# Block transposes on VectorE in place of TensorE transposes, and decay sums in six products, in a hybrid encoder layer

### Which function is being tuned?

```python
hn = rmsnorm(x, p['norm_mix_pre']) * (1 + sc1) + sh1
z, xbc, dt, q, k, v, gates = jnp.split(hn @ p['w_in'], IN_SPLITS, axis=-1)
y_ssm, conv_new, h_new = ssm_branch(z, xbc, dt, conv_ctx, h0, p)   # causal conv on x/B/C, chunked scan, grouped norm
y_att = swa(rope(q), rope(k), v, sinks)                            # window of 128, softmax with sinks
g_ssm, g_att = jnp.split(jax.nn.sigmoid(gates), 2, axis=-1)
merged = g_ssm * (y_ssm @ p['w_ssm_out']) + g_att * (y_att @ p['w_att_out'])
x = x + g1 * rmsnorm(merged @ p['w_out'], p['norm_mix_post'])
hn = rmsnorm(x, p['norm_ffn_pre']) * (1 + sc2) + sh2
gate, up = jnp.split(hn @ p['w_ffn_in'], 2, axis=-1)
gate, ffn_new = causal_dwconv(gate, ffn_ctx, ...)                  # width 3, over positions
x = x + g2 * rmsnorm((silu(gate) * up) @ p['w_ffn_out'], p['norm_ffn_post'])
```

### Which lines change?

Six turns move from TensorE to VectorE, which transposes blocks of 32x32; one instruction handles 32 partitions and 3 to 8 tiles. Gates, ups and C are read straight from PSUM, so ScalarE's and VectorE's copies into `ev4` and `c_tok` go, as do ScalarE's read-outs of what TensorE had turned. The scan's output is turned into `y_t` and scaled there. The sums of decays take six products in place of nine. The wait of the third block's product and of the last product is now for VectorE's transposes of the banks that they write.

```diff
+                def turn_keys():
+                    dve.wait_ge(k_ready, 1)
+                    for a in range(4):
+                        for f in range(4):
+                            c = slice(OQ * f, OQ * (f + 1))
+                            ins = dve.transpose(
+                                out=k_t[c].rearrange("p j (n t) -> p n j t", n=KT)[:, :, :, OQ * a:OQ * (a + 1)],
+                                in_=k_sb[OQ * a:OQ * (a + 1), :, 0:KV * HD].rearrange("p n (j d) -> p n j d", j=2)[:, :, :, c])
+                    ins.then_inc(k_turned, 1)
+
+                def turn_c(chunk):
+                    for a in range(OWN_G):
+                        q, bank_ = (0, LO_BANKS[a]) if chunk == OWN_G else (a + 1, LO_BANKS[chunk])
+                        tokens = psum[OQ * q:OQ * (q + 1), bank_, :].rearrange("p (g d) -> p g d", g=4)
+                        for f in range(4):
+                            c = slice(OQ * f, OQ * (f + 1))
+                            g = 4 * (chunk - 2)
+                            ins = dve.transpose(out=raw_ct[c, g:g + 4, OQ * a:OQ * (a + 1)], in_=tokens[:, :, c])
+                    ins.then_inc(c_turned, 1)
+
+                def turn_queries():
+                    heads_of = q_sb.rearrange("p (j d) -> p j d", d=P)
+                    for a in range(1, 4):
+                        for f in range(4):
+                            c = slice(OQ * f, OQ * (f + 1))
+                            ins = dve.transpose(out=q_t[c, :, OQ * a:OQ * (a + 1)], in_=heads_of[OQ * a:OQ * (a + 1), :, c])
+                    ins.then_inc(q_turned, 1)
+
+                turn_keys()
                 dve.wait_ge(own_used, Z_O)
...
                 rotate(q_sb.rearrange("p (h d) -> p h d", d=HD), QH, at[0], at[1], ("p (h d) -> p h d", dict(d=ROT)))
-                dve.tensor_copy(rt[:, 0, 0:1], q_sb[:, 0:1]).then_inc(q_ready, 1)
+                turn_c(2)
+                turn_c(3)
+                turn_queries()
...
                 def turned_y(n):
-                    dve.wait_ge(y_turned, n + 1)
-                    dve.tensor_tensor(y_t[:, 4 * n:4 * n + 4, :],
-                                      psum[:, 3 + n % 2, :].rearrange("p (a b) -> p a b", a=4)[:, :, OQ:],
-                                      bcast(snorm[:, 4 * n:4 * n + 4], OW), ALU.mult).then_inc(y_t_ready, 1)
+                    dve.wait_ge(y_scaled, 2 * n + 2)
+                    tiles = y[:, 512 * n:512 * n + 512].rearrange("p (a f) -> p a f", a=4)
+                    for g in range(OWN_G):
+                        for f in range(4):
+                            ins = dve.transpose(out=y_t[OQ * f:OQ * (f + 1), 4 * n:4 * n + 4, OQ * g:OQ * (g + 1)],
+                                                in_=tiles[OQ * (g + 1):OQ * (g + 2), :, OQ * f:OQ * (f + 1)])
+                    ins.then_inc(y_blocks, 1)
+                    dve.wait_ge(y_blocks, n + 1)
+                    dve.tensor_tensor(y_t[:, 4 * n:4 * n + 4, :], y_t[:, 4 * n:4 * n + 4, :], bcast(snorm[:, 4 * n:4 * n + 4], OW),
+                                      ALU.mult).then_inc(y_t_ready, 1)
...
+                def turn_chunk(b, c, out, done):
+                    n = FFN_TILES[b]
+                    for g in range(OWN_G):
+                        q, bank_ = (0, block_bank(b, g)) if c == OWN_G else (g + 1, block_bank(b, c))
+                        tokens = psum[OQ * q:OQ * (q + 1), bank_, 0:P * n].rearrange("p (a f) -> p a f", a=n)
+                        for f in range(4):
+                            ins = dve.transpose(out=out[OQ * f:OQ * (f + 1), 0:n, OQ * g:OQ * (g + 1)],
+                                                in_=tokens[:, :, OQ * f:OQ * (f + 1)])
+                    ins.then_inc(done, 1)
...
                 for b in range(len(FFN_TILES)):
-                    move_last_chunk(b)
-                    for e in (2 * b, 2 * b + 1):
-                        gate_conv(e)
-                        gate_times_up(e)
-
-                dve.wait_ge(gu_turned, STEPS)
+                    dve.wait_ge(own_used, FIN_O + KB * (b + 1))
+                    for h in range(2):
+                        turn_chunk(b, h, g_raw[h][:, :, FTAPS - 1:], gate_turned)
+                    for h in range(2):
+                        turn_chunk(b, h + 2, up_t[h], up_turned)
+                        gate_conv(2 * b + h)
+                        gate_times_up(2 * b + h)
+
+                dve.wait_ge(row_ready, 8)
...
                 def decay_sums():
-                    for n in range(TT):
-                        out = psum[:, 4, HEADS * n:HEADS * (n + 1)]
-                        after = range(n + 1, TT - 1)
-                        pe.matmul(out, mask_gt, da[:, n, :], start=True, stop=not after)
-                        for m in after:
-                            pe.matmul(out, ones[:], da[:, m, :], start=False, stop=m == TT - 2)
+                    flat = da[:].rearrange("p n h -> p (n h)")
+                    pe.matmul(psum[:, 4, 2 * HEADS:4 * HEADS], mask_gt, flat[:, 2 * HEADS:4 * HEADS], start=True, stop=True)
+                    pe.matmul(psum[:, 4, 0:2 * HEADS], mask_gt, flat[:, 0:2 * HEADS], start=True, stop=False)
+                    pe.matmul(psum[:, 4, 0:HEADS], ones[:], da[:, 2, :], start=False, stop=False)
+                    pe.matmul(psum[:, 4, 0:2 * HEADS], ones[:], flat[:, HEADS:3 * HEADS], start=False, stop=True)
...
-                    if k == 1:
-                        turn_keys()
-                    if k == 2:
-                        turn_c()
-                    if k == 3:
-                        turn_queries(0)
-                    if k == 4:
-                        turn_queries(1)
...
                 for u in range(KB // 2):
                     pair_unit(pe, ATT_O + u, att[:, :, OQ:], u, HI_BANKS, KB)
-                    if u in (1, 3):
-                        turn_y(u - 1)
-                        turn_y(u)
...
                 for b in range(len(FFN_TILES)):
                     if b >= 2:
-                        pe.wait_ge(chunk_act, OWN_G * (b - 1))
-                        pe.wait_ge(chunk_dve, OWN_G * (b - 1))
+                        pe.wait_ge(gate_turned, 2 * (b - 1))
+                        pe.wait_ge(up_turned, 2 * (b - 1))
                     for k in range(KB):
...
                         deep_unit(pe, FIN_O + KB * b + k, hn, k, P * FFN_TILES[b], LO_BANKS if b % 2 == 0 else MID_BANKS, KB)
-                        if b >= 1 and k in (1, 4):
-                            turn_gate_and_up(2 * (b - 1) + (k == 4))
-                pe.wait_ge(chunk_act, OWN_G * 2)
-                pe.wait_ge(chunk_dve, OWN_G * 2)
+                pe.wait_ge(gate_turned, 4)
+                pe.wait_ge(up_turned, 4)
                 for u in range(FT // 2):
                     pe.wait_ge(f_ready, 1 + max(e for e in range(STEPS) if FIRST_TILE[e] <= 2 * u + 1))
                     (pair_unit if u < FT // 2 - 1 else last_unit)(pe, FOUT_O + u, f_t, u, MID_BANKS, FT)
-                    if u in (0, 3):
-                        turn_gate_and_up(STEPS - 2 + (u == 3))
```

More of the change, by code:

```diff
@@ L190, in build @@
         da = sb("da", [P, TT, HEADS])
-        a_exp = sb("a_exp", [P, HEADS])
         decays = sb("decays", [P, (TT + 2) * HEADS])
+        a_exp = decays[:, 0:HEADS]
         w_end = sb("w_end", [P, TT, HEADS])
@@ L222, in build @@
             raw_c = [sb(f"raw_c{n}", [P, TAPS - 1 + WIN], F32, st) for n in range(2)]
-            raw_cc = sb("raw_cc", [P, GROUPS, CB], F32, st)
+            raw_ct = sb("raw_ct", [P, GROUPS, OW], F32, st)
+            raw_cc = raw_ct[:, :, OW - CB:]
             th = [sb(f"th{n}", [P, WIN], F32, st) for n in range(2)]
         sig = sb("sig", [P, 2 * D])
-        sb("conv_rest", [P, 2 * (TAPS - 1 + WIN) + GROUPS * CB + 2 * WIN - 2 * D + 32])
+        sb("conv_rest", [P, 2 * (TAPS - 1 + WIN) + GROUPS * OW + 2 * WIN - 2 * D + 32])
         g_st = ExitStack()
         cv = sb("cv", [P, 2, 3, WIN], F32, g_st)
-        c_tok = cv[:, 1, 0:2, :].rearrange("p q c -> p (q c)")
         x_dt = sb("x_dt", [P, GC], F32, g_st)
@@ L270, in build @@
         ev4 = sb("ev4", [P, 4, 512])
+        up_t = [ev4[:, n, 0:4 * OW].rearrange("p (a t) -> p a t", a=4) for n in range(2)]
         g_last = sb("g_last", [P, FT, FTAPS - 1], F32, top, "right")
@@ L301, in build @@
             "mod_normed dve_s".split())
[L303 to L307, removed]
+        const_set, mask_set, decay_mask, mod_added, zeroed, own_kept, edges_set, q_edge = map(
+            sem, "const_set mask_set decay_mask mod_added zeroed own_kept edges_set q_edge".split())
@@ L308, in build @@
+        (a_used, ada_used, turned, sq_summed, root_spread, kv_done, w_used, dt_done, dt_turned, sfx_done,
+         group_turned, state_done, y_done, scored, p_turned, att_done, row_done, mix_turned, hn_turned,
          own_used, bank_done) = map(
-            sem, "a_used ada_used turned sq_summed root_spread kv_done w_used dt_done dt_turned c_turned sfx_done k_turned q_turned "
```

(115 more changed lines are left out.)

22 lines of the change are left out of this document (9 added, 13 removed).

### What does the profiler show before the change?

How to read it: one execution, slowest core, us unless ns; L and a number is a source line. 1 busy time by engine, 2 the same in 40 slices (tenths; PEclk the granted TensorE clock), 3 DMA queues, 4 the chain that set the end, 5 groups by cost and what they waited for, 6 DMA issues and landing times.

```text
span 492.5 us, 9773 instructions; the slowest of 8 cores (487.2 to 492.5 us)
## 1 busy us (share of the span) xinstructions
PE 481.1 (98%) x4090; PEld 290.8 (59%) x4090; DVE 261.4 (53%) x535; ACT 199.0 (40%) x415; POOL 41.1 (8%) x54
## 2 busy tenths in 40 slices
PE   8899999999999999999999999999999999999994
PEld 3567763343868686877777785435655732334562
DVE  1466638608887777786868866323202501245323
ACT  4354456234564645545354535027021411223221
POOL 1011212000111020201111111000000000000000
PEclk9689999999999999999999999999999999999998
DMA  7999999999725353534427274999999999999930
GB/s 222 331 338 331 338 344 313 327 299 313 294 85 168 118 179 102 179 132 134 188 90 273 86 279 153 308 333 326 344 340 343 315 332 341 321 343 332 347 152 27
DMA packets 21739, 124.62 MB, mean 253 GB/s; under 512 B 2712, under 2 KB 5272, under 8 KB 9152
## 3 DMA queue, kind: packets, MB, share of 16 engines
q1 hardware_dynamic: 21552, 123.92, 74.6%
q10 hardware_dynamic: 144, 0.08, 0.1%
HBM read 122.28 MB, written 1.71 MB: 252 GB/s over the span
## 4 chain that ended last, share of the span: by engine, by line
PE 93%; DVE 3%; ACT 1%; DMA 1%; issue 0%; DVEq 0%; ACTq 0%
PE psum L408 38%; PE psum L397 8%; PE psum L399 8%; PE psum L398 8%; PE psum L1488 3%; PE psum L1521 3%; PE psum L1504 2%; PE psum L1323 2%; PE psum L1343 1%; PE psum L1530 1%; PE psum L1540 1%; PE psum L1350 1%; DMA early<-in_early 1%; PE psum L1699 1%; PE psum L1359 1%; PE psum L1351 1%
## 5 line engine op out<-in xcount | busy, mean ns | idle before, releaser
L397 PE MATMUL psum<-hp_hi,w_hi 128*128 128x512 f32 x168 | 66.7, 397 | 0.0
L399 PE MATMUL psum<-hp_hi,w_lo 128*128 128x512 f32 x168 | 65.7, 391 | 0.0
L398 PE MATMUL psum<-hp_lo,w_hi 128*128 128x512 f32 x168 | 65.6, 390 | 0.0
L974 DVE SCALAR_TENSOR_TENSOR cv<-raw_c,consts,cv 128x512 f32<-128x512 f32 x72 | 62.2, 864 | 2.6
L408 PE MATMUL psum<-raw_w,own 128*32 128x512 f32 x480 | 53.5, 594 | 0.0
L408 PE MATMUL psum<-raw_w,hn 128*32 128x512 f32 (+1 forms) x384 | 39.8, 567 | 0.0
L397 PEld LDWEIGHTS psum<-hp_hi,w_hi 128*128 128x128 f32 x168 | 31.6, 188 | 6.8 <-issue 0.8
L399 PEld LDWEIGHTS psum<-hp_hi,w_lo 128*128 128x128 f32 x168 | 31.5, 188 | 6.7
L398 PEld LDWEIGHTS psum<-hp_lo,w_hi 128*128 128x128 f32 x168 | 31.6, 188 | 6.1
L379 DVE TENSOR_TENSOR w_lo<-raw_w,w_hi 128x1024 fp32r<-128x1024 f32 (+1 forms) x29 | 34.2, 1182 | 0.0
L408 PEld LDWEIGHTS psum<-raw_w,own 128*32 128x32 f32 x480 | 14.7, 110 | 31.7 <-issue 31.4
(11 more groups left out here) (284 smaller groups left out, 784.1 us busy)
## 6 DMA issues: line engine op xcount, KB each, us to landing
raw_w<-in_o SPq DMA_DIRECT2D x51, 1024.0 KB, 17.3
raw_w<-in_ada SPq DMA_DIRECT2D x16, 1024.0 KB, 8.9
raw_more<-in_o SPq DMA_DIRECT2D x16, 1024.0 KB, 20.0
raw_w<-in_a SPq DMA_DIRECT2D x8, 1024.0 KB, 19.2
raw_w<-in_w SPq DMA_DIRECT2D x7, 1024.0 KB, 5.6
raw_w<-in_f SPq DMA_DIRECT2D x4, 896.0 KB, 18.8
raw_w<-in_w SPq DMA_DIRECT2D x7, 512.0 KB, 5.5
raw_more<-in_o SPq DMA_DIRECT2D x4, 768.0 KB, 17.3
```

The lines of the kernel that those rows point to most:

```text
L397: pe.matmul(bank(p), wh, hp_hi[:, k, 0:WIN], start=k == 0, stop=False)
L398: pe.matmul(bank(p), wh, hp_lo[:, k, 0:WIN], start=False, stop=False)
L399: mm = pe.matmul(bank(p), wl, hp_hi[:, k, 0:WIN], start=False, stop=k == KB - 1)
L974: ins = dve.scalar_tensor_tensor(out=out, in0=raw[:, k:k + WIN], scalar=cpar[:, t, k:k + 1], in1=out, op0=ALU.mult, op1=ALU.add)
```

### What were the times without the change?

| | |
|---|---|
| median of 3 runs | 493.4 us (492.81 to 495.12) |
| profiled execution: its own time | 494.31 us |
| span of its slowest core (core 5) | 492.5 us (the others 487.2 to 490.3) |
| TensorE (PE) busy | 481.1 us, 98% |
| VectorE (DVE) busy | 261.4 us, 53% |
| ScalarE (ACT) busy | 199.0 us, 40% |
| chain that ended last | PE 93%, DVE 3%, ACT 1%, DMA 1% |
| HBM | 122.28 MB read, 252 GB/s over the span |

### What was expected?

TensorE was taken to bound the kernel wherever the change acts, its products back to back. 11.1 us saved, less 0.6 ahead of the scan and 3.0 of waiting, gave 7.5 us: 486 us, range 482 to 492.

### Did it help?

New time over old: 1.003, so close to no change.

The changed kernel takes 495.36 us in the median against 493.76 us before it, measured beside each other: a ratio of 1.003, 95% interval 1.0017 to 1.0042. Forecast were 486 us (482 to 492). TensorE has less to do and the kernel is not faster, rather 0.3% slower.

What follows compares the result with a forecast made beforehand.

Steps and rivals of the forecast that it cites:

- What the change takes off TensorE: Whole kernel: 82 transposes leave TensorE and the decay sums go from 18 passes to 12, together 11.1 us.
- The wait of the last product: Feed-forward part: the product behind the third block needs the second block's banks, read out after about 19.3 us; TensorE waits 3.0 us.
- one block transpose, 32x128: VectorE: estimated at 0.28 us from a 512-column copy and a 384-column product; 3.4 us for twelve.
- VectorE, one block of channels: Gate and up stage: 4 x 3.4 us of transposes and two conv steps of about 4.6 us, 22.8 us.
- TensorE, one block (8 units): Gate and up stage: eight units of 24 passes at 2.71 us each, 21.7 us.
- TensorE, the third block: Gate and up stage: the third block is narrower and takes TensorE 16.3 us.
- Ahead of the scan: About 17 us of VectorE's block transposes fit nearly into its idle time there; 0.6 us charged.
- The path that was feared: Gates and ups: at twice the estimated block transpose VectorE needs 36 us a block, about 515 us; slower had chance 0.09.
- the transfers leave room for a gain of 7.5 us: Transfers are busy until about 472 us, some 9 us before the last product needs them; hardly more than 7.5 us fits.

### Why was the prediction wrong?

**The main cause.** Forecast was a gain of 7.5 us, measured a loss of 1.6 us. In the feed-forward part VectorE needs 23.9 us for a block of channels, of which 48 block transposes are 15.6 us; TensorE needs 20.8 us for the block's product. VectorE falls behind by 3.1 us a block, and the last product has to wait 7.84 us until it has read the second block's banks. Behind that wait TensorE runs 4.6 us at 1.2 GHz, which costs another 2.45 us (29.40 against 26.95 us for the same product). TensorE's own work fell by 6.5 us (90.3 to 83.8 us), the wait and the clock took 10.3 us: 3.8 us lost, and the two traces show 90.3 and 94.1 us for the part. The slowest core comes to this part 2.0 us earlier than before and leaves it 1.8 us later. With half of the ups left out of the computation, 3.9 us less for VectorE per block and the same products, the wait was 0.6 us and the kernel took 486.41 us, 0.985 of the time before. With gates and ups back on TensorE it took 490.90 us, 0.997.

**What the change takes off TensorE: right.** Forecast were 11.1 us. With only the scan output on VectorE and the six products for the decays, where 2.7 us were forecast, the kernel took 0.9945 of the time before, 2.7 us less (interval 1.7 to 3.7), and on every core of the traces the part with the decay sums became 0.67 us shorter and the part with the scan's output 2.4 us. In the feed-forward part it is 6.5 us in place of 5.6, since the transposes were 5.7 us and the six switches between units and transposes cost some 0.1 us each on top.

**The wait of the last product: the step that failed, 3.0 us forecast, 7.84 measured.** The forecast had VectorE fall behind TensorE in the feed-forward part, so that the last product waits until the second block's banks are read. That mechanism was right, and its terms were mis-sized, all the same way. It is a small difference of two large sums, so their errors showed whole:

| | forecast | measured |
|---|---|---|
| one block transpose, 32x128 | 0.28 us | 0.327 us start to start |
| VectorE, one block of channels | 22.8 us | 23.9 us |
| TensorE, one block (8 units) | 21.7 us | 20.8 us |
| VectorE behind at the end of the second block's product | 1.1 us | 3.1 us |
| from there to the last bank read | 18.2 us | 19.8 us |
| TensorE, the third block | 16.3 us | 15.2 us |
| wait: behind + read - third block | 3.0 us | 7.7 us |

Of the 4.7 us between forecast and table, 2.7 us are VectorE's terms and 2.0 us TensorE's. The 0.28 us came from a copy of 512 columns and a product of 384, about 1 ns a column and 0.15 us fixed. Block transposes of 96, 128 and 256 columns start every 0.295, 0.327 and 0.45 us: the same slope, but 0.2 us fixed. The product of 96 columns in 313 ns, which the forecast read as well and left out of the fit, already held 0.22 us fixed. The 2.71 us a unit came from units that stand between transposes and so hold the time of the switch; back to back they take 2.60 us, and the change itself made them back to back. The trace of the kernel before had this too: 25.89 us for the 240 passes of ten units.

**The half clock: missing in the sum.** The forecast had a wait of 3 us and charged only its length. The wait of 7.84 us was followed by 4.6 us at 1.2 GHz, and the product behind it took 28.6 to 29.5 us on all eight cores, against 26.95 us with the clock kept.

**VectorE's total as a bound: missing as well.** It needs 68.6 us from its first transpose to the last tiles, and the last units of the last product cannot start before. The wait and the clock are thus not separate prizes. With all the ups of a block turned ahead of its convolutions, and VectorE's work the same, the wait fell to 4.0 us, a new one of 3.3 us came for the last tiles, and the time stayed at 494.99 us. With 17 products that compute nothing put into the wait, the clock stayed up, and 1.4 us of waiting for the last tiles ate most of the 2.45 us: 494.47 us, 1.0018 of the kernel before, where the whole change has 1.003. A step of this size is within the runs' noise; the waits are read from the traces.

**Ahead of the scan: 0.6 us charged, about 4 us measured.** VectorE's 52 block transposes take 18.5 us busy (17 forecast), but they do not fill idle time only: the convolution of C and the split of the next weights stand behind them, in order, and TensorE waits for these. On the profiled core it stands 2.1 us, runs 3.3 us at half clock, which takes 1.65 us more, and stands another 0.6 us: 4.35 us. The half clock is no cost of its own here: two other cores stood 2.1 us, kept their clock and then stood 2.2 us, and all eight cores take the same 48.87 us for this part (from the eight small products behind the second unit of queries and C to the scan's first product), against 48.65 us before the change. So the delay, about 4.3 us, is a little more than what keys, C, queries and decay sums gave. With them on VectorE, and gates and ups on TensorE, the kernel took 490.90 us, with keys, C and queries back on TensorE too 489.81 us. That step is within the runs' uncertainty; by the traces it is 0.5 us, and 2.2 us on the cores whose clock falls behind the scan's first product. That VectorE's order causes the delay is read from the chain, which is VectorE's work back to back there, and was not tried alone.

**The path that was feared.** The forecast's way to a slower kernel was a block transpose at twice its estimate. That did not happen; an estimate 17% too low was enough, together with TensorE's units taken 4% too long, a half clock and a delay ahead of the scan that were not charged. The forecast also said that the transfers leave room for a gain of 7.5 us, hardly for more. That fits: with half of the ups left out TensorE ended some 8 us earlier, and two of the eight cores then waited 0.7 and 1.3 us for weights.

The Trainium skill, "VectorE: DVE Perf Modes", section "Rules for kernel authors", sends a transpose of 128x128 to TensorE where its result may lie in PSUM. The trace agrees in what the engines spend: eight tiles cost TensorE 1.02 us, while twelve block transposes, four tiles of 96 rows, cost VectorE 3.9 us.

### What carries over to other kernels?

Before work moves from a busy engine to one with idle time, lay out the receiving engine's whole period per block, instruction by instruction, beside the period that the busy engine will have afterwards, not the one it had. If the two are within 10%, the forecast is a difference of large numbers: take each term from back-to-back rows, and look behind every new wait of TensorE for a stretch at half clock: here 7.84 us of waiting cost 2.45 us more, and 2.1 us of waiting cost nothing more where the engine had to wait for VectorE again anyway. Here the parts with room to spare were worth keeping (scan output and decay sums, 2.7 us), and the ones that filled VectorE were not.

### What did the hardware show that was not expected?

- A block transpose on VectorE in float32 (32 partitions, 96 to 256 columns) costs about 1 ns a column and 0.2 us fixed from start to start, nearly the same from PSUM (310 to 314 ns busy for 128 columns) and from SBUF (302 ns).
- After TensorE stood 7.9 us, the product behind it took 28.6 to 29.5 us on all eight cores in place of 26.95 us; on the slowest core its granted clock was 0.50 for 4.6 us, and the wait cost 1.3 times its length (10.3 us for 7.84).
- After a wait of 2.1 us the clock fell on one core (0.50 for 3.3 us) and stayed at 1.00 on two others of the same execution (cores 4 and 7).
- One float32 pass of 256 columns of the idle products took 0.22 us, where the units' passes of the same width, which go to four groups of 32 output partitions in turn, came every 0.054 us (26.95 us for 496).
